# Block compression with K and V of one position as a pair of 64-row fp32r tiles instead of fp32 products of two positions

## The diff under test

The products of the compression go from fp32 to fp32r, with both factors split into a high and a low part and three products for each (high by high, low weight by high, high by low). One position, not two, is handled at a time: K in rows 0 to 63 and V in rows 64 to 127 of the same tile, with a product of 64 rows for each. ScalarE evicts the high part at full height, VectorE the low part after it; both also split the weights of the next chunk. Four positions are transposed, then the products of the four positions before follow. The loops are unrolled. The first eight page loads and the first two windows move from the compression to the start of the prompt stage. The hunks left out rename or merge semaphores of the projection.

```diff
--- before.py
+++ after.py
@@ -55,7 +55,7 @@
 ROWW = GL0 + 24 - KV0
 CHUNK_L = 8
 CHUNKS = BLK // CHUNK_L
-LP = CHUNK_L // 2
+RING = 8
 CHUNKF = CHUNK_L * KV
 QUAD = 4
 SLOTF = 5 * QUAD * KV
@@ -252,11 +252,16 @@
         return view(m.low[:, a:a + n] if a < LOW else m.zone[:, a - LOW:a - LOW + n], *shape)
 
     m.raw = [at(LOW, 2, CHUNKF), at(WORK + 5120, 2, CHUNKF)]
-    m.w1 = [at(WORK + 5120 * s + 2 * CHUNKF, 2, LP, HID) for s in range(2)]
-    m.blkT_p = at(PART1, 2, BLK // 2, 2 * PBLK)
-    m.blkT = [[at(PART1 + 1024 + 1024 * s + 512 * c, 512) for c in range(2)] for s in range(2)]
-    m.pe_in = at(PART1 + 3072, P)
-    m.hx = at(PART1 + 3472, 2, 2, NB_SEQ * NBLK + PBLK)
+    m.w1 = [at(WORK + 5120 * s + 2 * CHUNKF, CHUNK_L, HID) for s in range(2)]
+    z, low = a["zone"], a["low"]
+    m.blkp_raw = at(PART1, BLK, 2 * PBLK)
+    m.blkp = sb("blkp", low, [P, BLK, 4 * PBLK], F32R)
+    m.blkh = [sb(f"blkh{s}", low + 2048 + 1024 * s, [P, 512], F32R) for s in range(RING)]
+    m.blkl = [sb(f"blkl{s}", low + 2048 + 1024 * s + 512, [P, 512], F32R) for s in range(RING)]
+    m.w1h = [sb(f"w1h{s}", z + WORK - LOW + 2048 * s, [P, CHUNK_L, HID], F32R) for s in range(2)]
+    m.w1l = [sb(f"w1l{s}", z + WORK - LOW + 2048 * s + 1024, [P, CHUNK_L, HID], F32R) for s in range(2)]
+    m.pe_in = at(WORK + 10240, P)
+    m.hx = at(LOW + 1088, 2, 2, NB_SEQ * NBLK + PBLK)
     m.ht = at(LOW, 2, 2, NB_SEQ * NBLK + PBLK)
 
     m.slot = [at(SLOTF * s + (s // 2) * (LOW - 2 * SLOTF), 5, QUAD, KV) for s in range(4)]
...
@@ -825,29 +830,33 @@
 
     pb = m.pb
     ident = const(m, "ident")
-    pe_in, pe_turned, pe_kept = sem("pe_in"), sem("pe_turned"), sem("pe_kept")
+    pe_step = sem("pe_step")
+    PE_IN, PE_TURNED, PE_KEPT = 16, 17, 18
     w1_in = [sem("w1_in0"), sem("w1_in1")]
-    kt_turned, kt_kept, pblk_turned, pblk_kept = (
-        sem("kt_turned"), sem("kt_kept"), sem("pblk_turned"), sem("pblk_kept"))
-    blk_turned, blk_kept, hid_done = sem("blk_turned"), [sem("blk_kept_k"), sem("blk_kept_v")], sem("hid_done")
+    w1h_ready, w1l_ready = sem("w1h_ready"), sem("w1l_ready")
+    kt_turned, kt_kept, pblk_turned, pblk_step = (
+        sem("kt_turned"), sem("kt_kept"), sem("pblk_turned"), sem("pblk_step"))
+    PBLK_RAW, PBLK_HI, PBLK_LO = 2, 3, 4
+    blk_turned, blk_hi, blk_lo, hid_done, phid = (
+        sem("blk_turned"), sem("blk_hi"), sem("blk_lo"), sem("hid_done"), sem("phid"))
     hx_ready, gelu, gtanh, kc_mm, kc_kept = (
         sem("hx_ready"), sem("gelu"), sem("gtanh"), sem("kc_mm"), sem("kc_kept"))
     NBT = NB_SEQ * NBLK
+    GROUP = 4
+    pe_bias = lambda l: m.peT[:, l:l + 1]
 
     with nc.Block() as block:
         @block.sync
         def _(sp):
-            sp.dma_start(m.pe_in[0:BLK, :], m.cmp_pe[0].rearrange("l c d -> l (c d)")).then_inc(pe_in, 16)
+            sp.dma_start(m.pe_in[0:BLK, :], m.cmp_pe[0].rearrange("l c d -> l (c d)")).then_inc(pe_step, 16)
             for ck in range(CHUNKS):
                 s = ck % 2
                 if ck >= 2:
-                    sp.wait_ge(hid_done, 2 * LP * (ck - 1))
+                    sp.wait_ge(w1l_ready, ck - 1)
                 for c in range(2):
-                    sp.dma_start(m.w1[s][:, c, :, :],
-                                 m.cmp_w1[0, c].rearrange("(k a q) d h -> k (q d) a h", k=CHUNKS, q=2)[ck])\
+                    sp.dma_start(m.w1[s][HD * c:HD * c + HD, :, :],
+                                 m.cmp_w1[0, c, CHUNK_L * ck:CHUNK_L * ck + CHUNK_L].rearrange("l d h -> d l h"))\
                       .then_inc(w1_in[s], 16)
-            for b in range(2):
-                load_window(sp, m, b, b, sems)
 
         @block.gpsimd
         def _(pool):
@@ -855,30 +864,42 @@
                 if ck >= 2:
                     pool.wait_ge(blk_turned, CHUNK_L * (ck - 1))
                 load_chunk(pool, m, sems, ck)
-                if ck >= CHUNKS - 4:
-                    for e in range(2):
-                        load_pages(pool, m, 0, e, ck - (CHUNKS - 4), sems)
 
         @block.scalar
         def _(act):
+            def split_w1(ck):
+                s = ck % 2
+                act.wait_ge(w1_in[s], 32 * (ck // 2) + 32)
+                if ck >= 2:
+                    act.wait_ge(hid_done, CHUNK_L * (ck - 1))
+                act.activation(m.w1h[s][:, :, :], m.w1[s], ACT.Copy).then_inc(w1h_ready, 1)
+
             for br in range(2):
                 act.wait_ge(kt_turned, br + 1)
                 act.activation(m.kT[:, br, 0:SEQ], pb[4 + br][:, :], ACT.Copy).then_inc(kt_kept, 1)
-            act.wait_ge(pe_turned, 1)
-            act.activation(m.peT[:, :], pb[7][:, 0:BLK], ACT.Copy).then_inc(pe_kept, 1)
+            act.wait_ge(pe_step, PE_TURNED)
+            act.activation(m.peT[:, :], pb[7][:, 0:BLK], ACT.Copy).then_inc(pe_step, 1)
             act.wait_ge(kt_turned, 3)
             act.activation(m.kT[:, :, SEQ:TOK], pb[6][:, 0:2 * NS].rearrange("p (b t) -> p b t", b=2), ACT.Copy)\
                .then_inc(kt_kept, 1)
-            act.wait_ge(pe_kept, 1)
-            with act.Fori(0, CHUNKS // 2) as it:
-                for v in range(2 * CHUNK_L):
-                    lo = HD * (v % 2)
-                    act.wait_ge(blk_turned, it * (2 * CHUNK_L) + v + 1)
-                    act.activation(m.blkT[(v // 2) % 2][0][lo:lo + HD, :], pb[4 + v % 4][0:HD, :], ACT.Identity,
-                                   bias=m.peT[0:HD, bass.ds(it * (2 * CHUNK_L) + v, 1)]).then_inc(blk_kept[0], 1)
+            split_w1(0)
+            act.wait_ge(pblk_step, PBLK_RAW)
+            act.activation(m.blkp[:, :, 0:16], m.blkp_raw, ACT.Copy).then_inc(pblk_step, 1)
+            act.wait_ge(pe_step, PE_KEPT)
+            for l in range(BLK):
+                if l % CHUNK_L == GROUP and l // CHUNK_L + 1 < CHUNKS:
+                    split_w1(l // CHUNK_L + 1)
+                act.wait_ge(blk_turned, l + 1)
+                if l >= RING:
+                    act.wait_ge(hid_done, l - RING + 1)
+                act.activation(m.blkh[l % RING][:, :], pb[4 + l % 4][:, :], ACT.Identity, bias=pe_bias(l))\
+                   .then_inc(blk_hi, 1)
+            act.wait_ge(phid, 1)
+            for c in range(2):
+                last = act.activation(m.hx[:, c, :, NBT:NBT + PBLK],
+                                      pb[2 + c][:, 16:32].rearrange("p (g n) -> p g n", g=2), ACT.Copy)
+            last.then_inc(phid, 1)
             act.wait_ge(hid_done, BLK)
-            act.activation(m.hx[:, :, :, NBT:NBT + PBLK],
-                           pb[2][:, 0:32].rearrange("p (c g n) -> p c g n", c=2, g=2), ACT.Copy)
             for c in range(2):
                 act.activation(m.hx[:, c, :, 0:NBT].rearrange("p g (h n) -> p h g n", h=2),
                                pb[c][:, :].rearrange("p (h g n) -> p h g n", h=2, g=2), ACT.Copy)\
@@ -891,25 +912,35 @@
 
         @block.vector
         def _(dve):
-            dve.wait_ge(pe_kept, 1)
+            def split_w1(ck):
+                s = ck % 2
+                dve.wait_ge(w1h_ready, ck + 1)
+                dve.tensor_tensor(m.w1l[s][:, :, :], m.w1[s], m.w1h[s][:, :, :].bitcast(F32), ALU.subtract)\
+                   .then_inc(w1l_ready, 1)
+
+            dve.wait_ge(pe_step, PE_KEPT)
             for g in range(2):
                 dve.wait_ge(pblk_turned, g + 1)
-                for c in range(2):
-                    for par in range(2):
-                        lo, hi = HD * c, HD * par
-                        src = pb[g][lo:lo + HD, :].rearrange("p (b l q) -> p b l q", b=PBLK, q=2)[:, :, :, par]
-                        dst = m.blkT_p[hi:hi + HD, c, :, PBLK * g:PBLK * g + PBLK].rearrange("p l b -> p b l")
-                        pe_b = m.peT[lo:lo + HD, :].rearrange("p (l q) -> p l q", q=2)[:, :, par]
-                        last = dve.tensor_tensor(dst, src, pe_b.unsqueeze(1).broadcast_to([HD, PBLK, BLK // 2]),
-                                                 ALU.add)
-                last.then_inc(pblk_kept, 1)
-            with dve.Fori(0, CHUNKS // 2) as it:
-                for v in range(2 * CHUNK_L):
-                    lo = HD * (v % 2)
-                    dve.wait_ge(blk_turned, it * (2 * CHUNK_L) + v + 1)
-                    dve.tensor_scalar(m.blkT[(v // 2) % 2][1][lo:lo + HD, :], pb[4 + v % 4][HD:P, :],
-                                      m.peT[HD:P, bass.ds(it * (2 * CHUNK_L) + v, 1)], None, ALU.add)\
-                       .then_inc(blk_kept[1], 1)
+                dve.tensor_tensor(m.blkp_raw[:, :, PBLK * g:PBLK * g + PBLK].rearrange("p l b -> p b l"),
+                                  pb[g][:, :].rearrange("p (b l) -> p b l", b=PBLK),
+                                  m.peT[:, :].unsqueeze(1).broadcast_to([P, PBLK, BLK]), ALU.add).then_inc(pblk_step, 1)
+            split_w1(0)
+            dve.wait_ge(pblk_step, PBLK_HI)
+            dve.tensor_tensor(m.blkp[:, :, 16:32], m.blkp_raw, m.blkp[:, :, 0:16].bitcast(F32), ALU.subtract)\
+               .then_inc(pblk_step, 1)
```

(128 more changed lines are left out.)

## What the kernel has to compute

```python
def compress_blocks(kv, pe, w1, w2):
    B, L = kv.shape[:2]
    blocks = kv.reshape(B, L // BLK, BLK, N_KV, 2, HEAD_DIM) + pe[:, None]
    hid = jax.nn.gelu(jnp.einsum('bnlgcd,cldh->bngch', blocks, w1))
    return jnp.einsum('bngch,chd->bngcd', hid, w2)
```

## Baseline

| | before |
|---|---|
| median of 3 runs | 954.63 us (948.02 to 954.99) |
| the profiled execution | 951.2 us, span 949.4 us |
| TensorE busy in the span | 872.4 us (92%) |
| TensorE busy from 160 to 220 us, inside the compression loop | 58.9 of 60 us, granted clock 1.00 |
| compression loop, first transpose to last product | 132.2 to about 234 us |
| ScalarE, eviction of K, 64x512 (L877) | 64 times, mean 681 ns; idle before them 61.6 us, 59.1 of it until TensorE's transposes |
| VectorE, eviction of V, 64x512 (L910) | 64 times, mean 756 ns; idle before them 51.8 us, 49.0 of it until TensorE's transposes |
| split of 128x1024 weights in the MLP: ScalarE, VectorE | 1052 ns, 1216 ns |

### Profiler output for the unedited kernel

One profiled execution on the slowest core, in us unless ns is written; L12 is line 12 of the kernel. 1 busy time (PEld: TensorE's weight loads), 2 busy tenths in 40 slices (PEclk: granted clock), 3 DMA queues, 4 the chain that ended last, 5 costly groups with the idle time before them and its releaser, 6 DMA issues.

```text
span 949.4 us, 15754 instructions
## 1 busy us (share of the span) xinstructions
PE 872.4 (92%) x6263; PEld 766.6 (81%) x6263; DVE 440.8 (46%) x969; ACT 335.1 (35%) x594; POOL 120.3 (13%) x119
## 2 busy tenths in 40 slices
PE   5999969998689877899799999999999999999994
PEld 4999946665455454656699999999999999999994
DVE  5426435444566757556523743234333343334324
ACT  7501034444245556545423432123311341123202
POOL 0000001330433442552022000000000000000000
PEclk8999979999698997999899999999999999999997
DMA  8923046782500001542622222112222222222002
GB/s 279 350 74 117 12 135 222 279 292 91 221 2 0 0 13 66 208 166 91 181 89 89 90 89 70 58 55 83 88 88 88 88 88 88 88 88 88 0 0 100
DMA packets 48769, 102.51 MB, mean 108 GB/s; under 512 B 7498, under 2 KB 19166, under 8 KB 46429
## 3 DMA queue, kind: packets, MB, share of 16 engines
q1 hardware_dynamic: 41821, 68.47, 21.3%
q0 software_dynamic: 6912, 33.56, 9.4%
HBM read 97.61 MB, written 8.53 MB: 112 GB/s over the span
## 4 chain that ended last, share of the span: by engine, by line
PE 49%; DVE 1%; ACT 1%; issue 0%; DVEq 0%; ACTq 0%
PE bank L1916 49%; DVE low L1903 1%; ACT low L1829 0%; DVE wl L1842 0%; PE bank L1958 0%; ACT wh L1785 0%; ACT small L1835 0%; DVE small L1900 0%; DVE hT L1880 0%; DVE hT L1855 0%; DVE xl L1859 0%; ACT low L1799 0%; DVE xl L1848 0%; ACT xh L1801 0%; DVEq L1740 0%
## 5 line engine op out<-in xcount | busy, mean ns | idle before, releaser
L1916 PE MATMUL bank<-xh,wh 128*128 128x288 f32 x640 | 137.9, 297 | 4.3 <-DVE xl L1848 3.9
L1916 PE MATMUL bank<-xl,wh 128*128 128x288 f32 x640 | 137.5, 297 | 0.0
L1916 PE MATMUL bank<-xh,wl 128*128 128x288 f32 x640 | 137.5, 297 | 0.0
L1785 ACT ACTIVATE wh<-low 128x1024 fp32r<-128x1024 f32 x72 | 75.2, 1052 | 121.3 <-PE bank L1916 121.0
L1916 PE MATMUL bank<-ah,wh 128*128 128x288 f32 x512 | 109.7, 296 | 0.0
L1916 PE MATMUL bank<-al,wh 128*128 128x288 f32 x512 | 109.6, 296 | 0.0
L1916 PE MATMUL bank<-ah,wl 128*128 128x288 f32 x512 | 109.6, 296 | 0.0
L1916 PEld LDWEIGHTS bank<-xh,wh 128*128 128x128 f32 x640 | 103.8, 190 | 4.9 <-DVE wl L1842 4.1
L1916 PEld LDWEIGHTS bank<-xh,wl 128*128 128x128 f32 x640 | 103.7, 190 | 0.0
L1916 PEld LDWEIGHTS bank<-xl,wh 128*128 128x128 f32 x640 | 103.7, 190 | 0.0
L1880 DVE TENSOR_TENSOR hT<-bank,hT 128x288 f32<-128x288 f32 x64 | 26.3, 452 | 139.0 <-PE bank L1916 139.0
(11 more groups left out here) (313 smaller groups left out, 1316.6 us busy)
## 6 DMA issues: line engine op xcount, KB each, us to landing
low<-in_w_up SPq DMA_DIRECT2D x8, 2048.0 KB, 8.9
low<-in_w_down SPq DMA_DIRECT2D x8, 2048.0 KB, 7.8
zone<-in_cmp_w SPq DMA_DIRECT2D x16, 256.0 KB, 8.4
o_swin<-in_state_win SPq DMA_DIRECT2D x8, 504.0 KB
px<-in_x_prompt SPq DMA_DIRECT2D x4, 512.0 KB, 5.0
u_raw<-in_w_in SPq DMA_DIRECT2D x1, 2048.0 KB, 9.9
q_raw<-in_w_in SPq DMA_DIRECT2D x1, 2048.0 KB, 10.2
low<-in_state_win SPq DMA_DIRECT2D x4, 512.0 KB
```

The source lines that it names most:

```text
L1785: act.activation(wcols(m.wh, i), raw_cols(i), ACT.Copy).then_inc(wh_ready, 1)
L1916: last = pe.matmul(out(i, hf), w[wi], half(x[:, k, :], hf), start=first and part == 0, stop=end and part == 2)
```

## On the chip

New time over old: 1.0059, so slower.

| | before | after |
|---|---|---|
| median of 14 runs each, side by side | 951.56 us (946.98 to 954.99) | 957.02 us (953.54 to 958.85) |
| ratio after to before, 95% interval | | 1.0059 [1.0041, 1.0076] |
| profiled execution, span | 951.2 us, 949.4 us | 956.77 us, 954.9 us |
| start of the compression (SyncE's first load) | 122.78 us | 123.78 us |
| first product on a position | 135.67 us, 12.9 after the start | 145.23 us, 21.5 after the start |

The change is 0.6% slower. By stages of the two profiles: 1.0 us more ahead of the compression, 1.8 us less in it, 6.3 us more behind it; that makes the 5.5 us between the spans.

What follows compares the result with a forecast made beforehand. TensorE, busy 98% of the compression loop, was taken as the bound. About 8 us gained there less 5 us given back in the prompt left 3 to 4 us less: 951 us, range 934 to 965.

Steps and rivals of the forecast that it cites:

- the net gain of 3 to 4 us: Whole kernel: about 8 us gained in the compression, less 5 us given back at the prompt's start, leaves 3 to 4.
- The pair of 64-row tiles runs side by side: Compression products: the two 64-row products of a tile pair overlap, so 512 columns take about 0.23 us a pair.
- the one reason named for a slower kernel: Compression loop: if fp32r 64-row tiles do not overlap, 0.69 us more on 64 positions, about 995 us; slower had 0.17.
- 0.93: Products of one compression position, in us: three large pairs at 0.69 together and two small pairs at 0.24.
- The part for the small ones: Compression position: two small pairs at about 0.11 to 0.13 us each, 0.24, from thirty-two small prompt products taking 4.26 us.
- The 2.16 us for two full-height fp32 products: Evidence for overlap: four 64-row prompt score products of 512 columns end within 1.99 us, two full-height ones took 2.16.
- The loop wins about 8 us: Compression loop: a position falls from 1.55 to 1.42 us, 64 positions from about 100 to 91 us; gain about 8.
- The change of tile mode: Compression loop on TensorE: a fourth of the mode change falls to each position, 0.05 us.
- evictions on two engines at full height stayed hidden: Compression on ScalarE and VectorE: evictions with an eighth of a weight split each stay below 1.0 us a position, hidden.
- The splits delay the first product by about one microsecond: Start of the compression: splitting first the weights and prompt blocks delays the first product by about a microsecond.
- The moved page loads cost about 5 us: Start of the prompt: sixteen GpSimd page loads delay the first scaling; with some units ready behind it, 5 us lost.
- 7 had been forecast from the spacing of the loads: GpSimd's first prompt scaling: eight more page loads take 9.9 us against a 2.9 us gap, so it comes 7 us late.

## Afterwards

### Why the prediction went the wrong way

The forecast was a small gain, 951 us: about 8 us won in the compression, with 1 us allowed for a later start of its products, and 5 us lost in the prompt. Measured were 957.0 us against 951.6 before, 0.6% slower; that lies inside the range given (934 to 965), but on the other side of the kernel before. **The main cause is the start of the loop.** The fp32r products need the first weights split, so the first weights became urgent, and they landed 13 us after their issue because the gather of the next rows filled the DMA engines at the same time. Waiting for them, the first product came 8.5 us later in its stage than before. With that gather held until the weights had landed, and nothing else altered, they landed after 5.0 us, the first product came as early as before, and the kernel took 948.4 us, 8.6 less. That is 3.1 us less than the kernel before (951.5), the net gain of 3 to 4 us that had been forecast. Together with the page loads ahead of the prompt's first scaling, which cost 5.9 us (so much came back with eight of them put between the scalings), this turned a gain of 9.7 us in the loop into a loss.

- **The pair of 64-row tiles runs side by side.** Right. Both products of 512 columns of a pair end within 0.48 us of the pair's start, and a whole position of products takes 0.91 us; one after the other its six large products alone would take some 1.4 us (an estimate: 0.134 us for 288 columns in the MLP, scaled to 512, six times). So the one reason named for a slower kernel, tiles that do not overlap, was not what made it slower. 0.93 had been summed from the pace of the MLP's fp32r products and from small products. The part for the small ones came out by luck: the thirty-two records of the prompt that it was read from are sixteen fp32 products, and a pair of small fp32r tiles costs 0.11 us (0.34 for a large and a small pair, 0.23 for a large pair alone). The 2.16 us for two full-height fp32 products, against which the prompt's 1.99 us had been set, also held two small products; without them it is 1.88. The Trainium skill, "TensorEngine Tiling (Array Packing)", section "Tiling Modes", says that different tiles can load weights and multiply in parallel; the trace agrees, with 0.91 us for ten products of which six have 512 columns.
- **The loop wins about 8 us.** Right in mechanism and nearly in size: 1.42 us a position against 1.55 was forecast, 1.44 against 1.55 measured, 7.3 us for 64 positions. From first to last product it is 98.3 us before and 88.6 after, but of these 9.7 us some 2 are sixteen transposes (1.90 us in the loop) that the changed kernel has moved ahead of its first product. The change of tile mode had been put at 0.05 us a position without a row that shows it; the loop leaves 0.09 for it (5.75 us for four positions, less 3.64 of products and sixteen transposes of 0.11). TensorE was busy all of the 60 us from 160 to 220 us; evictions on two engines at full height stayed hidden, as forecast.
- **The splits delay the first product by about one microsecond.** This is the step that failed: 8.5 us (21.5 us into the stage against 12.9). Only the engines' own time for the splits was counted, not when their data arrive. The profile before had the missing number: its page gives these loads of 256 KB 8.4 us from issue to landing, in the median of all sixteen, and its view of the first microseconds 10.0 for the first four, while the DMA engines moved 280 to 430 GB/s from about 126 to 133 us. The kernel before did not feel it, since its first product came 12.3 us after the issue and nothing ahead of it used the weights. In the changed kernel the split stood at the head of ScalarE's queue, the evictions behind it, and the next transposes behind those, so TensorE stood idle for 11.1 us. The sixteen transposes after the wait took 3.67 us at a granted clock of 0.50, but the first sixteen of the kernel before took 3.68 at 0.50 too, so they are no part of the difference.
- **It is the landing and not the order of the queue.** With the first evictions put ahead of the split and the gather left alone, the first product came 4.9 us sooner, but the stage ended only 2.4 us sooner and the kernel took 955.0 us: TensorE waited 8.2 us for the weights and their split instead, and the next 10 us ran at a granted clock of 0.75. The Trainium skill, "DMA: Bandwidth & Descriptors", section "Rules for kernel authors", says that DMAs issued from several engines all run on the same 16 DMA engines and interleave. The trace agrees: the weights from SyncE's queue took 13.1 us beside GpSimd's gather and 5.0 without it.
- **The moved page loads cost about 5 us.** Right. From the prompt's start to the end the changed kernel takes 6.3 us longer; moving the loads alone, in the old kernel, lengthened that part by 5.6 us (and the kernel by 5 to 12), and spreading the second eight between the scalings gave 5.9 us back. The first scaling came 7.2 us later in its stage; 7 had been forecast from the spacing of the loads. A slower clock there does not explain it: with the loads moved alone, the granted clock of the first 16 us of the prompt stage was 0.68, against 0.69 in the kernel before.

The two losses are separate and together explain the outcome: with the gather held and the loads spread the kernel took 944.7 us against 950.0 before, 0.9932 [0.9899, 0.9964], with a compression 10.2 us shorter than before and the rest as long as before. Still open is why the first 16 us of the prompt stage ran at a granted clock of 0.50 with the loads spread alone and at 0.71 with the gather held as well; no run shows the reason.

### What to carry to other kernels

When a change puts a new step between a load and its first use, ask when that load lands (the profile of the kernel before gives it for every group of loads) and what it shares the DMA engines with, not only how long the step takes; a large transfer that isn't needed yet can wait for the small one that is. An engine that waits for data also holds back the ready work behind it in its queue (here four evictions, behind a wait of 10.7 us), but putting that work first mostly moves the idle time (11.1 us of it became 8.2 at another place) if the data are on the critical path. Loads issued by an engine that also computes cost their issue time (here 1.24 us each) as soon as they stand ahead of work that others wait for: spread them into its gaps.

### What was not expected of the hardware

Two weight loads of 256 KB took 13.1 us from first issue to use beside 2 MB gathered by another engine's queue, and 5.0 us without: issued 0.3 us behind the gather's first transfer, the small loads got no precedence. After a wait of TensorE of 8.2 us the granted clock was 0.50 over the next 5 us and 1.00 over the 5 behind them; in that run the first four positions of products took 6.2 us instead of 4.3, with TensorE busy throughout.
